# Separate FFN and projection streams merged with attention by share, with PSUM split two banks for scores, two for accumulators, four for dense products

## The chip, the cores and the metric

The kernel runs on the eight NeuronCores of one Trainium2 chip. Each core takes two of the sixteen sequences of the batch and computes them alone; there is no exchange between cores. The metric is the device time of the slowest core, in microseconds (us). A core has TensorE (PE in the profile; PEld are its weight loads), VectorE (DVE), ScalarE (ACT), GpSimd (POOL) and SyncE (SP). In this kernel SP and POOL issue all DMAs; POOL issues those that change the type from float32 to bfloat16.

## What is computed

One decoder layer: a norm, one input projection, two kinds of attention side by side, an output projection, and an FFN.

```python
xn = rms_norm(h, ln1_w)
proj = xn @ w_in                      # 1024 -> 2840, cut into the inputs of both mixers
o_nsa = nsa_mixer(...)                # 8 query heads, 2 KV heads, width 64
o_ret = retention_mixer(...)          # 4 heads, chunks of 128
h = h + concat([o_nsa, o_ret]) @ w_out
hn = rms_norm(h, ln2_w)
h = h + square(relu(hn @ w_up)) @ w_down        # 1024 -> 4096 -> 1024
```

`nsa_mixer` has three branches for each head, mixed by sigmoid gates: attention to 127 compressed key blocks (an MLP makes them from 32 rows each), to the eight best blocks of 64 keys (chosen by the compressed branch's probabilities), and to a window of 256 keys. Queries and keys are normed and rotated. `retention_mixer` is a chunkwise recurrence with decay, a norm per head and a swish gate. x is 16 x 2048 x 1024 float32; the products run in bfloat16.

## The kernel before

The two sequences of a core are cut into chunks of 512 rows (`CH`), eight in all (`NT`). For each chunk three kinds of work are written as lists of steps, each step with a planned cost in us of TensorE:

- `dense_proj(m)`: from the normed and transposed chunk (`T8`) the eight weight tiles of `PROJ_KEYS` (B, C, CK, CV, A, R, E, F) are used in turn. A step `proj` is a product of 8 matmuls (1.71 us planned); `rn` is the product that averages the squares and `rot` the one that turns halves for the rotation (0.22 each); `rv` and `rg` are value and gate products of retention. ScalarE and VectorE empty each product from PSUM, and the next step of the chain reads what they wrote. Together 47 us planned.
- `attention(n)`: for 2 KV groups, the stages c (compressed), w (window), s (selected), 4 heads each; a `score` step fills a PSUM bank, ScalarE's exponential (L950) empties it, and two pieces later a `pv` step multiplies it with the values into an accumulator bank. Between them stand the top-8 selection, mask transposes (`maskT`) and 24 steps of retention (`ret`). 29 to 65 us planned, by the chunk's place in its sequence; 832 scores in all.
- `dense_ffn(n)`: transposes of the attention's output, `wout`, the second norm (`ln`, `T`), then up products (U0 to U7), whose relu (ScalarE) and square (GpSimd) go to `actT`, and down products (D0 to D7). 129 us planned.

`whole()` runs passes it = -1 to 8. In a pass attention(it) is merged with one dense list: `dense(it)` is dense_ffn(it-1) and, after it, dense_proj(it+1). `merged` takes from each list so that the planned costs done stay in proportion, subject to `after` (steps that must come first). So pass -1 has projections alone, pass 0 attention and projections, passes 1 to 6 all three, pass 7 attention and FFN, pass 8 the FFN alone. The one tile `T8` holds the transposed rows of FFN and projections in turn; the norm and transposes of chunk n+2 stand within the last down products of dense_ffn(n).

The merged plan is one order, and all five engines follow it: each engine's program walks through the plan and issues its part of each step, so each engine's queue is in plan order. Semaphores tell of results; a step that waits holds up all that stands behind it on its engine.

PSUM has 8 banks in three rings (`RING`): S (scores, mask transposes, retention) 3, P (accumulators) 2, F (all dense products and their small steps) 3. A ring hands out its banks in turn, and a product first waits until its bank has been emptied (`evac`).

Weights: tiles of 1 MB (bfloat16) go through four slots, `WS[i % 4]`, in order of use. The first use of each tile (chunk 0) comes from the float32 input by a POOL DMA that casts, issued when the tile four places earlier is free (`wfree`). At its `wuse`, SP writes it to `wcache` in DRAM, and all later uses are SP loads from there (L1445). A slot is reused only when it has been read and, if it was cached, written.

At the start SP loads constants and x, POOL loads the first four tiles with its constants between them, and VectorE sets tiles to constant values (L992 to L1007). The step `init` makes PE, ACT and DVE wait for all constants and VectorE's memsets before any norm.

## Time and profile before

| | us |
|---|---|
| median of 3 runs | 2337.07 |
| all three | 2330.33, 2337.07, 2400.68 |
| the profiled execution | 2331.9 |
| its span, slowest core (6) | 2330.4 |
| spans of the eight cores | 2323.4 to 2330.4 |
| mean granted TensorE clock of the cores | 0.916 to 0.919 |

Times in rows are us from the span's start. A busy time is the union of an engine's instructions. The granted clock is that of TensorE as a share of 2.4 GHz; in this trace it is at each moment either 1.0 or 0.5 (1.2 GHz), and the number for a stretch is the mean. An idle time stands in front of the instruction that ended it, with what released it.

### The profile page before, as it was taken

What the parts mean: (1) busy time and instruction counts of PE and PEld (TensorE: products, weight loads), DVE (VectorE), ACT (ScalarE), POOL (GpSimd) and SP (SyncE); (2) the same over time, 40 slices, a digit from 0 to 9 for tenths busy, and PEclk for the clock granted to TensorE, in tenths of its full rate; (3) what the DMA queues carried; (4) which work ended last, traced back from release to release, by engine and by line L of the source; (5) the groups of instructions that cost most, each with busy time, mean ns of one, the idle gap of its engine ahead of it and who ended that gap; (6) DMA issues with size and microseconds to landing.
All of it is one profiled execution on the core that took longest, in us unless ns stands there. A gap on an engine that the chain in (4) does not pass through costs nothing.

```text
span 2330.4 us, 44736 instructions; the slowest of 8 cores (2323.4 to 2330.4 us)
## 1 busy us (share of the span) xinstructions
PE 1925.9 (83%) x13529; PEld 1055.3 (45%) x13776; DVE 1133.7 (49%) x2652; ACT 1038.3 (45%) x2081; POOL 421.1 (18%) x412
## 2 busy tenths in 40 slices
PE   1756769788799878999779977899879987899899
PEld 0424344344455535545344444445445553555444
DVE  5547653356525464354553665346553546533302
ACT  1444443244544555545533354435454455655420
POOL 2020114300232021310213102220113202121041
PEclk9877779898799998999879988999979998999999
DMA  9842559983233522325223432335323352222433
GB/s 166 173 137 73 100 114 186 202 232 126 101 110 128 192 82 92 119 101 191 82 85 133 165 136 83 127 129 174 115 93 127 119 183 73 93 108 92 163 127 127
DMA packets 76689, 300.66 MB, mean 129 GB/s; under 512 B 9488, under 2 KB 31024, under 8 KB 50864
## 3 DMA queue, kind: packets, MB, share of 16 engines
q1 hardware_dynamic: 47376, 269.78, 33.0%
q0 software_dynamic: 29088, 28.01, 9.5%
q8 instruction: 125, 2.05, 0.4%
q14 instruction: 100, 0.82, 0.1%
HBM read 282.21 MB, written 43.57 MB: 140 GB/s over the span
## 4 chain that ended last, share of the span: by engine, by line
PE 64%; DVE 12%; issue 9%; ACT 6%; DMA 5%; POOL 3%; DVEq 1%; ACTq 0%; another core or an unknown queue 0%; POOLq 0%; SPq 0%
PE pb L799 19%; PE pb L783 17%; PE pb L648 5%; PE pb L524 4%; PE pb L687 4%; PE pb L766 3%; PE pb L578 3%; DMA sb_WS<-w_down 3%; PE pb L605 2%; DVE sb_rw L1063 2%; POOL sb_ge L1404 2%; PE pb L506 1%; DVE sb_rw L1071 1%; ACT sb_rows L830 1%; DVE sb_T L1049 1%
## 5 line engine op out<-in xcount | busy, mean ns | idle before, releaser
L950 ACT ACTIVATE sb_PT<-pb 128x512 bf16<-128x512 f32 (+2 forms) x832 | 456.1, 574 | 438.6 <-PE pb L687 169.7
L799 PE MATMUL pb<-sb_WS,sb_actT 128*128 128x512 bf16 x1988 | 473.8, 382 | 28.0 <-DMA sb_WS<-w_down 21.6
L783 PE MATMUL pb<-sb_T,sb_WS 128*128 128x512 bf16 x1997 | 483.4, 387 | 15.6 <-DVE sb_T L1049 12.8
L1427 POOL TENSOR_TENSOR sb_actT<-sb_relu_t 128x512 bf16<-128x512 f32 x256 | 267.3, 1044 | 637.0 <-ACT sb_relu_t L984 615.9
L1324 DVE TENSOR_TENSOR sb_xh<-sb_xh,pb 128x512 f32<-128x512 f32 x256 | 175.0, 687 | 340.2 <-PE pb L799 333.9
L984 ACT ACTIVATE sb_relu_t<-pb 128x512 f32<-128x512 f32 x256 | 152.9, 597 | 332.4 <-PE pb L783 300.3
L783 PEld LDWEIGHTS pb<-sb_T,sb_WS 128*128 128x128 bf16 x2048 | 195.0, 99 | 224.4 <-issue 30.5
L799 PEld LDWEIGHTS pb<-sb_WS,sb_actT 128*128 128x128 bf16 x2048 | 192.3, 98 | 222.7 <-issue 26.9
L524 PE MATMUL pb<-sb_T,sb_WS 128*128 128x512 bf16 x685 | 190.6, 424 | 35.8 <-DVE sb_rw L1063 15.1
L648 PE MATMUL pb<-sb_QT,sb_ksT 128*128 128x512 bf16 (+3 forms) x583 | 193.7, 359 | 16.9 <-ACT sb_QT L959 11.2
L1404 POOL TENSOR_SCALAR sb_ge<-sb_ge 128x512 f32<-128x512 f32 x32 | 61.4, 1920 | 733.6 <-ACT sb_ge L925 733.4
L687 PEld LDWEIGHTS pb<-sb_vs_aug,sb_PT 128*128 128x128 bf16 x2176 | 138.3, 100 | 113.7 <-issue 23.9
L687 PE MATMUL pb<-sb_vs_aug,sb_PT 128*128 128x65 bf16 x2176 | 164.1, 197 | 15.3 <-ACT sb_PT L950 11.9
L578 PE MATMUL pb<-sb_WS,sb_T 128*128 128x512 bf16 x499 | 122.6, 390 | 23.7 <-DVE sb_rw L1063 22.9
L524 PEld LDWEIGHTS pb<-sb_T,sb_WS 128*128 128x128 bf16 x704 | 70.1, 106 | 132.9 <-issue 79.8
L766 PE MATMUL pb<-sb_WS,sb_mT 128*128 128x512 bf16 x486 | 116.4, 390 | 8.6 <-ACT sb_mT L845 4.0
L506 PE MATMUL pb<-sb_ident,sb_rows 128*128 128x128 bf16 x512 | 45.3, 240 | 80.9 <-DVE sb_rows L1038 73.3
L655 PE MATMUL pb<-sb_tri,sb_ident 128*128 128x128 bf16 x512 | 98.8, 227 | 3.6 <-ACT sb_QT L959 2.9
L648 PEld LDWEIGHTS pb<-sb_QT,sb_ksT 128*128 128x128 bf16 x640 | 60.8, 100 | 51.0 <-issue 29.7
L578 PEld LDWEIGHTS pb<-sb_WS,sb_T 128*128 128x128 bf16 x512 | 48.0, 100 | 78.3 <-issue 32.4
L648 PE MATMUL pb<-sb_QT,sb_kwT 128*128 128x384 bf16 (+1 forms) x352 | 74.8, 289 | 10.4 <-DVE sb_kz L1252 6.4
L1049 DVE TENSOR_TENSOR sb_T<-pb,sb_lnw 128x1024 bf16<-128x1024 bf16 x64 | 78.1, 1220 | 8.0 <-PE pb L506 7.3
(183 smaller groups left out, 2490.3 us busy)
## 6 DMA issues: line engine op xcount, KB each, us to landing
sb_WS<-wcache SPq DMA_DIRECT2D x175, 1024.0 KB, 5.3
sb_xr<-x SPq DMA_DIRECT2D x64, 512.0 KB, 3.9
wcache<-sb_WS SPq DMA_DIRECT2D x25, 1024.0 KB, 11.0
out<-sb_xh SPq DMA_DIRECT2D x32, 512.0 KB, 4.1
sb_WS<-w_up POOLq DMA_DIRECT2D x8, 1024.0 KB, 21.9
sb_WS<-w_down POOLq DMA_DIRECT2D x8, 1024.0 KB, 19.1
sb_WS<-w_in POOLq DMA_DIRECT2D x5, 1024.0 KB, 24.8
sb_WS<-wcache SPq DMA_DIRECT2D x7, 560.0 KB, 6.8
```

Of the source, the lines that this page charges most:

```text
L524: mm = pe.matmul(bank[b], w[:, kc, TCOL[name]:TCOL[name] + 128], T8[:, kc, :], start=kc == 0, stop=kc == 7, skip_group_check=True)
L578: mm = pe.matmul(bank[b], T8[:, kc, t * 128:(t + 1) * 128], w[:, kc, :], start=kc == 0, stop=kc == 7, skip_group_check=True)
L648: mm = pe.matmul(bank[b][:, col:col + hi - lo], kmat[:, g, at_ * 128:(at_ + 1) * 128], q[:, lo:hi], start=i == 0, stop=stage == "c", skip_ ...
L687: mm = pe.matmul(o3[:, qs, :], pt[:, c0:c0 + 128], v, start=opening, stop=last, skip_group_check=True)
L766: mm = pe.matmul(bank[b], mT[t % 2][:, kc, :], w[:, kc, :], start=kc == 0, stop=kc == 7, skip_group_check=True)
L783: mm = pe.matmul(bank[b], w[:, kc, fs * 128:(fs + 1) * 128], T8[:, kc, :], start=kc == 0, stop=kc == 7, skip_group_check=True)
L799: mm = pe.matmul(bank[b], actT[p % 2][:, i, t * 128:(t + 1) * 128], w[:, i % 4, nh * 512:(nh + 1) * 512], start=i == 0, stop=i == 7, skip_ ...
L950: act.activation(PT[slot][:, lo:hi], bank[b][:, lo:hi], AF.Exp, scale=0.125).then_inc(*up("act_exp"))
L984: act.activation(relu_t[fs % 2], bank[b], AF.Relu).then_inc(*up("act_up"))
L1324: dve.tensor_tensor(dst, dst, bank[b], ALU.add).then_inc(*up("dve_res"))
L1404: pool.tensor_scalar(ge[t % 2], ge[t % 2], 1.0, 1e18, ALU.add, ALU.min).then_inc(*up("pool_proj"))
L1427: pool.tensor_tensor(actT[p % 2][:, i, :], relu_t[fs % 2], relu_t[fs % 2], ALU.mult).then_inc(*up("pool_up"))
```

## The change

1. `whole()` merges three lists by share: attention(it), dense_ffn(it-1) and dense_proj(it+1) all run through the whole pass. `merged` takes the next step of the list that is least far by its share. A "gap" is a place in a list where it holds back while others go on; attention gets one of 5 at its end.
2. `T8` becomes two tiles, `T8["x"]` and `T8["h"]`. The norm and transposes of chunk m+1 stand at the end of dense_proj(m); those of chunk 0 stand in `opening()`, ahead of `init`, and wait only for ln1's weight, the identity, x and two memsets.
3. `RING`: S 2 banks, P 2, F 4.
4. Weight slots: FFN tiles take slots 0 and 1 in turn, projection tiles 2 and 3 (all four while there is no FFN, chunks 0 and 1). w_down is cut by 1024 rows and 512 columns instead of by 512 rows. Projection tiles are written to the cache at chunk 1 instead of chunk 0 (`stored_at`), so chunk 1 too is loaded with a cast.
5. To make room, `xw` and `ysb` have one buffer instead of two, and the scratch for GpSimd's DMA descriptors is 4096 instead of 8192.
6. In dense_proj `rv` and `rg` steps alternate.
7. Start-up: SP loads ln1's weight and x first; seven memsets move from VectorE to GpSimd, after its fourth weight load, each with a wait for itself; `init` waits for them.
8. The load of c_E has two semaphores by turns, and a wait of GpSimd there is gone.

The core of the diff:

```diff
-    nc = bass.Bass("TRN2", target_bir_lowering=False, dynamic_dma_scratch_size=8192)
+    nc = bass.Bass("TRN2", target_bir_lowering=False, dynamic_dma_scratch_size=4096)
...
     PROJ_KEYS = ("B", "C", "CK", "CV", "A", "R", "E", "F")
-    FFN_KEYS = ("O0", "O1", "U0", "U1", "U2", "U3", "D0", "D1", "U4", "U5", "D2", "D3", "U6", "U7", "D4", "D5",
-                "D6", "D7")
+    FFN_KEYS = ("O0", "O1", "U0", "U1", "U2", "U3", "D00", "D01", "U4", "U5", "D10", "D11", "U6", "U7", "D20",
+                "D21", "D30", "D31")
...
         rows = [sb(f"rows{i}", [128, D], BF16) for i in range(2)]
-        T8 = sb("T8", [128, 8, CH], BF16)
+        T8 = {what: sb("T8" + what, [128, 8, CH], BF16) for what in "xh"}
...
-        RING = {"S": (0, 3), "P": (3, 2), "F": (5, 3)}
+        RING = {"S": (0, 2), "P": (2, 2), "F": (4, 4)}
...
-            return mixed + todo
+            return mixed + todo + [("gap", 5.0)]
...
-                    for fc in (2 * p - 2, 2 * p - 1):
-                        o.append((0.0, ("wuse", (f"D{fc}", n))))
-                    for t in range(4):
-                        for nh in range(2):
+                    for nh in range(2):
+                        key = (f"D{p - 1}{nh}", n)
+                        o.append((0.0, ("wuse", key)))
+                        for t in range(4):
                             o.append((1.71, ("down", n, p - 1, t, nh)))
-                        if p == 4:
-                            o.append((0.0, ("store", n, t)))
-                        if n + 2 < NT:
-                            if p == 3:
-                                if t >= 2:
-                                    o.append((0.5, ("T", n + 2, "x", t - 2)))
-                                o.append((0.0, ("ln", n + 2, "x", t)))
-                            if p == 4 and t < 2:
-                                o.append((0.5, ("T", n + 2, "x", t + 2)))
-                    for fc in (2 * p - 2, 2 * p - 1):
-                        o.append((0.0, ("wfree", (f"D{fc}", n))))
+                            if p == 4 and nh == 1:
+                                o.append((0.0, ("store", n, t)))
+                        o.append((0.0, ("wfree", key)))
             return o
...
-            add(("rv", m, 1), ("rv", m, 2), ("rv", m, 3), ("wfree", ("E", m)), ("wuse", ("F", m)), ("rg", m, 0))
-            add(("rg", m, 1), ("rg2", m, 0), ("rg", m, 2), ("rg2", m, 1), ("rg", m, 3), ("wfree", ("F", m)))
-            add(("rg2", m, 2), ("rg2", m, 3))
+            add(("wuse", ("F", m)), ("rg", m, 0), ("rv", m, 1), ("rg2", m, 0), ("rg", m, 1), ("rv", m, 2))
+            add(("rg2", m, 1), ("rg", m, 2), ("rv", m, 3), ("wfree", ("E", m)), ("rg2", m, 2), ("rg", m, 3))
+            add(("wfree", ("F", m)))
+            if m + 1 < NT:
+                add(("ln", m + 1, "x", 0), ("ln", m + 1, "x", 1))
+                o.append(("gap", 4.0))
+                add(("rg2", m, 3))
+                o.append((0.5, ("T", m + 1, "x", 0)))
+                add(("ln", m + 1, "x", 2))
+                o.append(("gap", 2.0))
+                o.append((0.5, ("T", m + 1, "x", 1)))
+                add(("ln", m + 1, "x", 3))
+                o.append(("gap", 2.0))
+                o.append((0.5, ("T", m + 1, "x", 2)))
+                o.append(("gap", 2.0))
+                o.append((0.5, ("T", m + 1, "x", 3)))
+                o.append(("gap", 3.0))
+            else:
+                add(("rg2", m, 3))
             return o
...
-        def merged(a, f, past):
-            ta = sum(c for c, _ in a)
-            tf = sum(c for c, _ in f if c != "gap")
-            k = tf / ta if ta else 0.0
-            f = [(s * k, None) if c == "gap" else (c, s) for c, s in f]
-            tf = sum(c for c, _ in f)
-            ia = jf = 0
-            da = df = 0.0
-            while ia < len(a) or jf < len(f):
-                can_a = ia < len(a) and (after(a[ia][1]) is None or after(a[ia][1]) in past)
-                can_f = jf < len(f) and (f[jf][1] is None or after(f[jf][1]) is None or after(f[jf][1]) in past)
-                if can_a and (not can_f or da * tf <= df * ta):
-                    c, st = a[ia]
-                    da += c
-                    ia += 1
-                else:
-                    c, st = f[jf]
-                    df += c
-                    jf += 1
+        def merged(streams, past):
+            paid = [sum(c for c, _ in s if c != "gap") for s in streams]
+            total = sum(paid)
+            streams = [[(st * p / total, None) if c == "gap" else (c, st) for c, st in s] for s, p in zip(streams, paid)]
+            full = [sum(c for c, _ in s) for s in streams]
+            done = [0.0] * len(streams)
+            place = [0] * len(streams)
+            while any(place[i] < len(s) for i, s in enumerate(streams)):
+                best = None
+                for i, s in enumerate(streams):
+                    if place[i] < len(s):
+                        st = s[place[i]][1]
+                        if st is None or after(st) is None or after(st) in past:
+                            if best is None or done[i] / full[i] < done[best] / full[best]:
+                                best = i
+                c, st = streams[best][place[best]]
+                done[best] += c
+                place[best] += 1
                 if st is not None:
                     past.add(st)
                     yield st
 
         def whole():
             yield ("load",)
-            yield ("init",)
+            yield ("start",)
+            yield from opening()
             past = set()
             for it in range(-1, NT + 1):
-                yield from merged(attention(it) if 0 <= it < NT else [], dense(it), past)
+                streams = []
+                if it + 1 < NT:
+                    yield ("cs", it + 1)
+                if 0 <= it < NT:
+                    streams.append(attention(it))
+                if it >= 1:
+                    streams.append(dense_ffn(it - 1))
+                if it + 1 < NT:
+                    streams.append(dense_proj(it + 1))
+                yield from merged(streams, past)
             yield ("end",)
 
         plan = list(whole())
+        keys = [st[1] for st in plan if st[0] == "wuse"]
+        item = {k: i for i, k in enumerate(keys)}
+        slot_of = []
+        slot_last = [None] * 4
+        prev_of = {}
+        next_of = {}
+        turns = [0, 0]
+        for i, (kind, n) in enumerate(keys):
+            proj = kind in PROJ_KEYS
+            if proj and n <= 1:
+                at_ = (2, 3, 0, 1)[turns[0] % 4]
+            else:
+                at_ = 2 + turns[0] % 2 if proj else turns[1] % 2
+            turns[0 if proj else 1] += 1
+            slot_of.append(at_)
+            if slot_last[at_] is not None:
+                prev_of[i] = slot_last[at_]
+                next_of[slot_last[at_]] = i
+            slot_last[at_] = i
+
+        def wslot(key, pattern, **kw):
+            return WS[slot_of[item[key]]].rearrange(pattern, **kw)
+
+        def stored_at(kind):
+            return 1 if kind in PROJ_KEYS else 0
+
...
                             pe.wait_ge(*tok["actT", n, p, i])
                         mm = pe.matmul(bank[b], actT[p % 2][:, i, t * 128:(t + 1) * 128],
-                                       w[:, i % 4, nh * 512:(nh + 1) * 512], start=i == 0, stop=i == 7,
+                                       w[:, i, :], start=i == 0, stop=i == 7,
                                        skip_group_check=True)
                     mm.then_inc(*up("pe_down"))
                     tok["down", n, p, t, nh] = b, at("pe_down")
-                    tok["wlast", (f"D{2 * p}", n)] = tok["wlast", (f"D{2 * p + 1}", n)] = at("pe_down")
-                    tok["actT_read", p % 2] = at("pe_down")
+                    tok["wlast", key] = tok["actT_read", p % 2] = at("pe_down")
...
-                    dve.memset(vs_aug, 1.0)
-                    dve.memset(vw_aug, 1.0)
+                    dve.memset(ss, 0.0).then_inc(*up("dve_init"))
+                    tok["init_ln"] = at("dve_init")
+                    evac[:] = [tok["init_ln"]] * 8
+                    dve.memset(kcw, 0.0)
+                    dve.memset(vcw, 0.0)
                     dve.memset(vcmp_aug, 0.0)
                     dve.memset(kcmpT, 0.0)
                     dve.memset(vcmpT, 0.0)
-                    dve.memset(ksT, 0.0)
-                    dve.memset(kwT, 0.0)
-                    dve.memset(QT[64:96, :, :], 0.0)
                     dve.memset(rqx, 0.0)
-                    dve.memset(kcw, 0.0)
-                    dve.memset(vcw, 0.0)
-                    dve.memset(kz, 0.0)
-                    dve.memset(mneg[0], 0.0)
-                    dve.memset(mneg[1], 0.0)
-                    dve.memset(ss, 0.0).then_inc(*up("dve_init"))
+                    dve.memset(kz, 0.0).then_inc(*up("dve_init"))
                     tok["init"] = at("dve_init")
-                    evac[:] = [tok["init"]] * 8
+                elif kind == "start":
...
                     tok["const", 0] = at("const_sw")
                     load(2)
                     load(3)
+                    for dst, value in ((mneg[0], 0.0), (mneg[1], 0.0), (vs_aug, 1.0), (vw_aug, 1.0),
+                                       (ksT[96:128, :, :], 0.0), (kwT[64:128, :, :], 0.0), (QT[64:96, :, :], 0.0)):
+                        pool.memset(dst, value).then_inc(*up("pool_init"))
+                        pool.wait_ge(*at("pool_init"))
...
-                    for dst, src in ((lnw1, lnw1_d), (lnw2, lnw2_d), (qkw, qkw_d), (zeta8, cd["c_zeta8"]),
+                    sp.dma_start(lnw1, lnw1_d).then_inc(*up("lnw_in", 16))
+                    tok["lnw"] = at("lnw_in")
+                    for u in range(2):
+                        r0 = xuse[u][2] * 128
+                        sp.dma_start(xr[u], x_d[0, r0:r0 + 128, :]).then_inc(*up(f"xr_in{u}", 16))
+                        tok["xr", u] = at(f"xr_in{u}")
```

## Rows read from the trace of the kernel before

**Rows 1.** The page: its first lines and part 1.
```profile
span 2330.4 us, 44736 instructions; the slowest of 8 cores (2323.4 to 2330.4 us)
PE 1925.9 (83%) x13529; PEld 1055.3 (45%) x13776; DVE 1133.7 (49%) x2652; ACT 1038.3 (45%) x2081; POOL 421.1 (18%) x412
```

**Rows 2.** Projection stretches: length; busy PE, PEld, DVE, ACT, POOL; PEclk, DMA share, GB/s.
```profile
508.00:604.00 96.00, 71.55 (x521) 41.68 (x527) 54.68 (x120) 51.79 (x106) 12.74 (x8) 0.86 0.38 140
...
1882.00:1982.00 100.00, 77.00 (x575) 45.43 (x583) 53.93 (x117) 55.63 (x112) 12.74 (x8) 0.87 0.31 111
sum 592.00, PE 445.62 PEld 261.08 DVE 331.50 ACT 322.00 POOL 76.51; mean PE 74.27 PEld 43.51 DVE 55.25 ACT 53.67 POOL 12.75
```

**Rows 3.** The same view of the FFN stretches of passes 2 to 6.
```profile
604.00:781.00 177.00, 167.20 (x1209) 90.04 (x1233) 86.03 (x214) 83.85 (x167) 35.88 (x38) 0.97 0.36 127
...
sum 882.00, PE 822.09 PEld 438.94 DVE 419.17 ACT 386.86 POOL 179.80; mean PE 164.42 PEld 87.79 DVE 83.83 ACT 77.37 POOL 35.96
```

**Rows 4.** Waits of PE: us in total, times, longest.
```profile
PE pb L687 <- ACT sb_PT L950: 61.1, 25, 9.0
...
PE pb L578 <- DVE sb_rw L1063: 22.9, 15, 2.9
...
PE pb L799 <- DMA sb_WS<-w_down: 21.6, 3, 10.4
```

**Rows 5.** Timeline, 866 to 872 us: start, length, engine, [idle before <-releaser].
```profile
866.41 0.60 ACT L925 ACTIVATE sb_ge<-pb 128x512 f32<-128x512 f32 x1 [2.00 <-POOL sb_rgw L1412]
871.37 0.38 PE L687 MATMUL pb<-sb_vcmp_aug,sb_PT 128*128 128x65 bf16 x4 [6.56 <-ACT sb_PT L950]
```

**Rows 6.** The view of rows 2, of other stretches.
```profile
134.00:155.00 21.00, 3.26 (x24) 2.16 (x23) 5.45 (x7) 11.71 (x24) 9.87 (x8) 0.63 0.55 160
134.00:303.00 169.00, 106.61 (x815) 64.51 (x825) 106.58 (x292) 79.99 (x172) 27.80 (x24) 0.76 0.40 89
303.00:508.00 205.00, 168.80 (x1136) 90.97 (x1156) 88.00 (x228) 71.67 (x141) 47.75 (x52) 0.89 0.88 185
...
2215.00:2330.00 115.00, 111.28 (x501) 50.16 (x509) 22.03 (x32) 19.11 (x32) 33.25 (x32) 0.99 0.36 128
```

**Rows 7.** The list of DMA issues: count, KB each, us to landing.
```profile
sb_WS<-wcache SPq DMA_DIRECT2D x175, 1024.0 KB, 5.3
...
wcache<-sb_WS SPq DMA_DIRECT2D x25, 1024.0 KB, 11.0
...
sb_WS<-w_up POOLq DMA_DIRECT2D x8, 1024.0 KB, 21.9
...
sb_WS<-w_out POOLq DMA_DIRECT2D x2, 1024.0 KB, 10.3
```

**Rows 8.** Scores and exponentials: timeline at 2175 us; the page, part 5.
```profile
2175.53 0.38 PE L648 MATMUL pb<-sb_QT,sb_ksT 128*128 128x512 bf16 x1
2175.39 1.57 ACT L950 ACTIVATE sb_PT<-pb 128x512 bf16<-128x512 f32 x3 [1.31 <-PE pb L687]
L950 ACT ACTIVATE sb_PT<-pb 128x512 bf16<-128x512 f32 (+2 forms) x832 | 456.1, 574 | 438.6 <-PE pb L687 169.7
```

**Rows 9.** The start: timeline, the longest landing, and GpSimd's kinds of work.
```profile
56.32 1.01 PE L524 MATMUL pb<-sb_T,sb_WS 128*128 128x512 bf16 x2 [1.58 <-DVE sb_T L1049]
7.33 4.33 DVE L998 MEMSET sb_ksT<- 128x5120 bf16 x1 [1.01 <-issue]
11.74 1.30 POOL L1353 DMA_DIRECT2D sb_WS<-cmp_wk  x1
22.20 1.15 POOL L1353 DMA_DIRECT2D sb_WS<-cmp_wv  x1 [9.16 <-issue]
sb_WS<-cmp_wk POOLq DMA_DIRECT2D x1, 1024.0 KB, 29.5
174.95 0.39 POOL L1419 CAST sb_state_bf<-sb_state 128x256 bf16<-128x256 f32 x1 [28.56 <-DVE sb_state L1274]
L1404 POOL TENSOR_SCALAR sb_ge<-sb_ge 128x512 f32<-128x512 f32 x32 | 61.4, 1920 | 733.6 <-ACT sb_ge L925 733.4
```

173 lines of the change are left out of this document (79 added, 94 removed).

## The prediction

> **What bounds the kernel now.** I read the page's first part first. TensorE is busy 1925.9 of 2330.4 us (83%), the other engines at most 49% [rows 1], so the question is where TensorE idles for 404 us and where it works at a low clock. One execution runs ten passes, it = -1 to 8. Pass 1 to pass 6 hold everything: attention of chunk it, FFN of chunk it-1, projections of chunk it+1. The starts of the FFN and projection instructions give their borders, and I had the busy time listed by stretch.
>
> In the projection stretches of passes 1 to 6 TensorE is busy 445.62 of 592 us (75%), at a granted clock of 0.85 to 0.89 (0.86 in the first, 0.87 in the last) [rows 2]. In the FFN stretches of passes 2 to 6 it is busy 822.09 of 882 us (93.2%), at 0.95 to 0.97 [rows 3]. Attention is laid equally thickly over both, so the difference is the projection chains: product, square, mean product, logarithm, exponential, rotation, three VectorE operations, with one product at a time between them. The same shows in the list of what TensorE waited for: first, outside the start-up, the exponential's tile ahead of a PV product, then VectorE's sb_rw at the value projections [rows 4]. One example: at 866 us ScalarE waits 2.00 us for GpSimd's gate product, twice in a row, three attention exponentials stand queued behind it, and TensorE loses 6.56 us [rows 5].
>
> Outside the six passes: pass 0 (134 to 303 us) has neither FFN nor a full engine, 106.61 busy of 169 us at 0.76, its first 21 us nearly empty [rows 6]. The FFN stretch of pass 1 takes 205 us where the others take 176 (882/5), since its weights come as float32 with a cast from GpSimd's queue and are written to the cache; TensorE waited 21.6 us for them [rows 4, 6].
>
> **The change, part by part.** All terms are against the profiled execution's own 2331.9 us (span 2330.4 us, 1.5 around it), which is 5 us under the median of the three runs.
>
> A. Projections are laid among FFN products in passes 1 to 6, and the next chunk has its own T8, so the two no longer have to follow one another. Nothing is computed less. The projection stretches hold 445.62 x 0.865 = 385.5 us of full-clock work. At the clock and fill of the FFN stretches (0.962 and 0.932) that is 385.5 / 0.962 / 0.932 = 430 us, 162 less than 592. What covers the chains is the FFN's 129 us of planned products for 47 us of projection: after each projection product (1.71 planned us) about 8 us of others follow. But rn and rot steps are planned at 0.22 and follow each other after one product, and each GpSimd, VectorE and ScalarE step must still fit into queues of which VectorE's and ScalarE's are 56 and 54% full (331.50 and 322.00 of 592 us) [rows 2]. I take 85%: **-138 us**. Bounds: -162, and -49 (30%) if the waits mostly move. Were the FFN cover gone, the whole 146 us of idle time would stay, as pass 0 shows.
>
> B. FFN weights get two slots instead of a share in four. From the cache this is cheap: one load lands in 5.3 us at the median [rows 7], and its slot is freed a whole tile before it is needed (planned 6.84 us, about 13 us with attention and projections between). Chunk 0 is different. Its 18 tiles come by GpSimd's queue: 10.3 us for w_out, nearly alone, 21.9 for w_up with two or three underway and stores of 11.0 beside them [rows 7]. With two slots the load of tile i+2 starts only when tile i is done and stored, with one other tile to work on. I estimate 14.5 us to landing beside a store and 1 us for issue and handover, between those two rows: 15.5 us a tile, 18 x 15.5 + 10 for the opening = 289 us for pass 1. It takes 301 now, and term A already took 0.85 x (96 - 71.55 x 0.86 / 0.962 / 0.932) = 23 of it. So **+11 us**. Bounds: at 12 us a tile TensorE is the bound, -38; at 20 us a tile the pass takes 370, +92. GpSimd also stands still while it waits for the store, and the FFN squares and ScalarE's next relu, and behind it the exponentials, queue behind that; the upper bound contains it.
>
> C. Scores, mask transposes and retention share two PSUM banks instead of three. A bank is then wanted one use sooner. I took the 976 uses in order (832 scores, 16 mask transposes, 128 of retention) and set each start against the end of the evacuation two uses earlier. 110 of them would come too early, by 141 us in all. The last is the score at 2175.53, the third in 0.67 us, while the three exponentials that empty their banks run from 2175.39 for 1.57 us [rows 8]. 50 of the 141 us lie in passes 0 and 7, where few dense products stand between. Some 32 are bursts like that of 871 us, a wait counted in A. Of the other 109 I take a third, since within a burst a stall makes the next one smaller: **+36 us**. Bounds: 0 and +141.
>
> D. Dense products get four banks. The waits that it can shorten are rot evacuations behind which a product queues, 22.9 us at the value projections [rows 4], mostly counted in A. For pass 0 and the start: **-4 us** (0 to -15).
>
> E. The norms and transposes of chunk 1 move from the head of pass 0 (21 us with 3.26 busy) into the tail of pass -1, with their x loads issued earlier. Most of those 21 us are waits for x and go, but nothing covers the chain of four in the tail (I estimate 7 us, a third of the 21), and the float32 projection weights of chunk 1 now come in pass 0, hidden in a pass of 169 us with a DMA share of 0.40 [rows 6]. I take **-10 us** (0 to -16). Later, these norms sit among attention and FFN steps and cost nothing; uncovered they would cost those 7 us each.
>
> F. The start. The first product begins at 56.32 [rows 9]. It waits now for transposes of rows that start at about 38 us; these move up, but the product still waits for the constants and now also for seven memsets, 19,328 elements a partition, on GpSimd after its fourth weight load. That was issued at 22.20, after 9.16 us in which GpSimd waited for nothing that the profile shows; with half the descriptor scratch I let the wait last, at worst, until the load before it lands, 11.74 + 29.5 = 41.2 us. Memsets of GpSimd of more than one element a partition are not in the trace. VectorE takes 4.33 us for 5120 elements (16 us in all), GpSimd's cast 0.39 us for 256 (29 us), its tensor_scalar 1.92 us for 512 (72 us) [rows 9]. So ready at 40 to 114 us, by the cast and the middle of the issue times 61; fewer stores in the way give about as much back. **0 us** (-16 to +57).
>
> G. Pass 8 has the FFN alone: two slots, tiles of about 7 us, loads of 5.3 plus handover, and the first U tile exposed behind w_out: **+4 us** (0 to +15). The single xw and ysb buffers are each freed before the next of their kind, a chunk row apart: 0. Splitting w_down by column halves keeps bytes and products the same: 0.
>
> Sum: -138 + 11 + 36 - 4 - 10 + 0 + 4 = -101, so 2331.9 - 101 = **2231 us**.
>
> **Rivals.** (1) *Full cover.* A at -162, B at -38, C at +10: 2331.9 - 162 - 38 + 10 - 10 = 2132 us. For it: the FFN stretches keep 93% through the same attention. Against: pass 1 is near its DMA limit (share 0.88) [rows 6]. (2) *Late weights in pass 1.* B at its upper bound, 81 more than my term: 2312 us. For it: 21.9 us loads; against: only one or two would now be underway, and a lone one takes 10.3. (3) *The waits only move.* A at -49 instead of -138: 2320 us. ScalarE's queue is shared, so a projection wait on it stops exponentials wherever it stands [rows 5]. (4) *Two score banks decide: slower.* Without C the sum is 2195; from (2337 - 2195) / 976 = 0.15 us a use the kernel is slower than before, from 0.20 by over 2%. If on two uses in five TensorE stands for a whole exponential (0.574 us mean [rows 8]), that is 0.23 us a use, 224 us: 2419 us. Against: in passes 1 to 6 the median start is 1 to 4 us after the evacuation two uses earlier. (5) *The clock falls with denser work.* At 0.865 throughout instead of about 0.955, the 1925.9 x 0.917 = 1766 us of full-clock work take 193 us more: 2424 us. Against: from 2215 us, 111.28 busy of 115 us and the clock is 0.99 [rows 6]; what stands before low clock in this trace are thin stretches, as 134 to 155 us. The Trainium skill, "TensorE: Matmul & The Clock Gate", on the peak-current limiter, says that dense matmuls on three or more cores of a die bring it to 13/16 of the clock; by that rule the same work would take 2174 us busy, about 325 more than in my sum. The trace disagrees: eight cores run this, and 0.99 was granted in the densest stretch.
>
> **Chances.** Forecast 0.53; (1) 0.15; (2) 0.13; (3) 0.08; (4) 0.08; (5) 0.03. The range 2140 to 2330 leaves out most of (1), (4) and (5). Faster by over 2% (below 2290; 2% is about what a measurement of this kernel can tell from no change): the forecast, (1), and the near ends of (2) and (3), 0.74. Within 2%: the rest of (2) and (3), 0.17. Slower: 0.09.
>
> **What would show it.** A: one stretch a pass, with 90% busy or more and a clock of 0.95; the VectorE sb_rw waits at value projections nearly gone. B: pass 1 between 270 and 310 us, with DMA waits at up and down products of 1 to 4 us each. C: waits of scores and retention products on ScalarE and VectorE grow from some 45 to 80 us. F: first product between 40 and 75 us. The forecast is wrong if passes 2 to 6 stay over 265 us on average (now 276), or if pass 1 exceeds 330 us.

## The result: slower, and the profile after

The changed kernel takes 1.0393 times the time before, 95% interval [1.0305, 1.0481]; its profiled execution took 2416.8 us against 2331.9. The forecast was 2231 us, in a range of 2140 to 2330, so it was wrong by sign. Executions in which the cores of one die had a lower granted clock than the others are slower, and no ratio in this document uses them. First the page:

```profile
span 2415.1 us, 44980 instructions; the slowest of 8 cores (2398.5 to 2415.1 us)
...
PE 1967.3 (81%) x13776; PEld 1056.7 (44%) x13776; DVE 1114.1 (46%) x2645; ACT 1044.6 (43%) x2081; POOL 451.8 (19%) x428
```

TensorE's 1967.3 us busy can't be set against the 1925.9 of [rows 1]: there 247 of the 13776 matmuls have no record. PEld, which is whole in both, is the same. To see where the 85 us are, I took the start of the first matmul of each pass from the timeline, in both kernels:

| stretch | before | after | difference | forecast |
|---|---|---|---|---|
| start to pass 1 | 295.7 | 319.2 | +23.5 | -8 (E, D, 6 of C) |
| pass 1 | 293.1 | 296.0 | +2.9 | -12 (23 of A, B) |
| passes 2 to 6 | 1377.5 | 1409.5 | +32.0 | -92 (-115 of A, 23 of C) |
| pass 7 | 219.4 | 244.8 | +25.4 | +6 (6 of C) |
| pass 8 | 144.6 | 145.7 | +1.1 | +4 (G) |

The differences add up to +84.9, the forecasts to -101 before rounding (C is shared out as its 141 us are, 50 to passes 0 and 7). Passes 2 to 6 average 282 us, where 265 was the line at which I would call the forecast wrong. (The prediction set the border of pass 1 at another instruction, and so had 301 us for it before; by this table's border its 289 us are 281.) Passes 2 to 6 on a core of which nearly all matmuls are recorded, in the view of rows 2; first before (core 3):

```profile
589.00:1966.00 1377.00, 1209.96 (x8663) 657.53 (x8661) 695.64 (x1646) 655.85 (x1315) 242.66 (x231) 0.93 0.37 124
```

and after (core 1), with the passes around them:

```profile
165.00:319.00 154.00, 106.70 (x795) 64.49 (x793) 99.22 (x276) 74.77 (x160) 21.27 (x20) 0.78 0.58 129
319.00:615.00 296.00, 241.44 (x1652) 128.97 (x1651) 141.16 (x332) 122.15 (x244) 63.64 (x62) 0.90 0.73 169
615.00:2025.00 1410.00, 1211.43 (x8636) 653.00 (x8634) 688.71 (x1642) 651.87 (x1299) 243.42 (x227) 0.94 0.33 119
2025.00:2269.00 244.00, 207.27 (x1624) 112.11 (x1623) 86.15 (x248) 118.81 (x226) 36.38 (x37) 0.94 0.27 97
```

Idle time is length less busy time: 167 us before, 199 after. Busy time is the same within 2 us, at a clock of 0.94 against 0.93; TensorE is busy for 86% of the stretch, where 90 was foretold. So neither part of term A came: the idle time did not shrink, and the work did not get faster. What TensorE waited for (us in total, times, longest):

```profile
PE pb L708 <- DVE sb_sctmp L1224: 46.8, 19, 6.9
PE pb L669 <- ACT sb_PT L972: 46.1, 65, 5.6
...
PE pb L545 <- POOL sb_QT L1408: 45.8, 1, 45.8
PE pb L804 <- DVE sb_T8h L1068: 33.1, 7, 7.3
PE pb L787 <- DMA sb_WS<-wcache: 33.0, 7, 5.8
...
PE pb L626 <- DMA sb_WS<-wcache: 17.0, 4, 7.1
...
PE pb L599 <- DVE sb_rw L1082: 4.5, 3, 1.6
```

The wait at the value projections did nearly go: 4.5 us where it was 22.9 [rows 4]; how much of that is interleaving, e2 and e15 show below. New in the list are the output projection (L787) and the compression MLP (L626), which wait for weight tiles from the cache, 33.0 and 17.0 us; nothing waited for the cache before. The first up product (L804) waits for the second norm's transposes, 33.1 us; before, that was

```profile
PE pb L783 <- DVE sb_T L1049: 12.8, 8, 2.0
```

The score products (L669) wait for the exponential 65 times, 46.1 us; the PV products' wait for it, 61.1 us before [rows 4], has shrunk to 7.1. (L708's 46.8 us for the scores of the selection are an old wait in another size, 29.9 before.)

For the idle time of passes 2 to 6 I put each idle stretch of TensorE down to the step of the plan that it stands before. The same for eight of the experiments below (us), each on a core with nearly all matmuls recorded. The heads give the banks for scores and for dense products in these passes, and whether FFN and projections are interleaved:

| idle before | before | e2 | after | e1 | e4 | e6 | e15 | e5 | e7 | e11 |
|---|---|---|---|---|---|---|---|---|---|---|
| banks; interleaved | 3, 3; no | 2, 4; no | 2, 4; yes | 3, 3; yes | 2, 4; no | 2, 4; no | 2, 4; no | 2, 4; yes | 2, 4; yes | 3, 3; yes |
| projection steps | 61.8 | 38.5 | 32.3 | 67.2 | 69.6 | 40.4 | 41.1 | 14.1 | 15.0 | 58.8 |
| scores, mask transposes, retention | 26.1 | 82.9 | 55.8 | 20.8 | 51.4 | 50.6 | 50.6 | 70.6 | 68.0 | 24.4 |
| PV | 63.6 | 28.1 | 27.2 | 16.8 | 17.5 | 18.3 | 17.7 | 21.0 | 19.8 | 16.3 |
| wout | 2.8 | 1.9 | 26.4 | 36.2 | 1.6 | 0.9 | 0.9 | 2.5 | 5.1 | 16.9 |
| up and down | 7.7 | 7.7 | 40.2 | 28.6 | 15.6 | 10.5 | 10.5 | 14.5 | 14.1 | 12.4 |
| transposes | 5.0 | 1.7 | 16.7 | 14.7 | 24.4 | 23.5 | 24.4 | 21.2 | 21.4 | 12.2 |
| sum | 167.0 | 160.9 | 198.6 | 184.3 | 180.2 | 144.4 | 145.1 | 143.9 | 143.4 | 141.0 |

The row of the projections can't be read as the work of interleaving alone. With the banks of the change and nothing else (e2) it falls from 61.8 to 38.5 us, and the row of the scores rises from 26.1 to 82.9. With the banks of before, the interleaved kernels e1 and e11 have 67.2 and 58.8 us there, about as much as before. So how the banks are split moves the waits from one product to another. And the sum is 141 to 145 us, interleaved or not, in the five kernels (e6, e15, e5, e7, e11) that have the second `T8` and are rid of most of the waits at the borders, which come next.

How a weight tile comes late, at the border from pass 2 to 3 (timeline, the issues of SP and the products of TensorE):

```profile
898.85 1.89 PE L820 MATMUL pb<-sb_WS,sb_actT 128*128 128x512 bf16 x8
899.23 5.92 SPq L1517 DMA_DIRECT2D out<-sb_xh  x4
...
901.20 1.89 PE L820 MATMUL pb<-sb_WS,sb_actT 128*128 128x512 bf16 x8
...
905.31 1.83 SPq L1468 DMA_DIRECT2D sb_WS<-wcache  x1
...
907.81 1.89 PE L787 MATMUL pb<-sb_WS,sb_mT 128*128 128x512 bf16 x8
...
915.31 3.57 PE L787 MATMUL pb<-sb_WS,sb_mT 128*128 128x512 bf16 x8 [5.61 <-DMA sb_WS<-wcache]
```

The last down product (L820) ends at 903.1, and with it the last w_down tile. Its slot takes the second w_out tile; SP is still issuing output stores until 905.15, so that load goes out at 905.31. TensorE is through with its product of the first tile at 909.7 and stands for 5.61 us until 915.31. This load took 9.8 us from issue to landing, where the median of the loads from the cache is 5.4. The compression MLP has the same: the tiles of B and C fill both projection slots until the last product that needs them, and the loads of the next tiles can only be issued then, 8.05 us before the MLP begins:

```profile
1831.58 1.26 SPq L1468 DMA_DIRECT2D sb_WS<-wcache  x3
...
1839.63 2.63 PE L626 MATMUL pb<-sb_kcw,sb_WS 128*128 128x64 bf16 x21 [5.61 <-DMA sb_WS<-wcache]
```

The start, on GpSimd's queue and TensorE:

```profile
21.06 1.03 POOL L1397 DMA_DIRECT2D sb_QT<-c_cmask  x1 [10.93 <-issue]
...
39.38 1.16 POOL L1372 DMA_DIRECT2D sb_WS<-cmp_wk  x1 [14.77 <-issue]
51.36 1.15 POOL L1372 DMA_DIRECT2D sb_WS<-cmp_wv  x1 [10.82 <-issue]
52.50 0.98 POOL L1408 MEMSET sb_mneg<- 128x384 bf16 x2
...
57.55 4.36 POOL L1408 MEMSET sb_ksT<- 32x5120 bf16 x1
...
64.80 5.21 POOL L1408 MEMSET sb_QT<- 32x6144 bf16 x1
```

```profile
70.79 2.72 PE L545 MATMUL pb<-sb_T8x,sb_WS 128*128 128x512 bf16 x6 [45.80 <-POOL sb_QT L1408]
```

GpSimd issues the fourth weight tile at 51.36, before at 22.20 [rows 9]; the memsets run from there to 70.01, and the first product begins at 70.79 instead of 56.32 [rows 9].

### The profile page after: what moved, and what is told of

Its sections match the earlier page's. It is cut to its first block, busy times and chain, and to the rows that moved or that the text cites. A ratio compares the mean times of both kernels' runs of the same rounds, so it can differ in the third digit from the quotient of the medians.

```text
span 2415.1 us, 44980 instructions; the slowest of 8 cores (2398.5 to 2415.1 us)
## 1 busy us (share of the span) xinstructions
PE 1967.3 (81%) x13776; PEld 1056.7 (44%) x13776; DVE 1114.1 (46%) x2645; ACT 1044.6 (43%) x2081; POOL 451.8 (19%) x428
## 4 chain that ended last, share of the span: by engine, by line
PE 59%; DVE 14%; issue 10%; DMA 7%; ACT 7%; POOL 2%; DVEq 1%; ACTq 0%; SPq 0%; POOLq 0%
PE pb L804 17%; PE pb L820 15%; PE pb L669 6%; PE pb L545 4%; DMA sb_WS<-wcache 4%; PE pb L599 3%; PE pb L708 3%; PE pb L787 3%; PE pb L626 2%; ACT sb_PT L972 2%; DMA sb_WS<-w_down 2%; DVE sb_rw L1082 1%; DVE sb_rw L1090 1%; ACT sb_rows L852 1%; DVE sb_T8h L1068 1%
## 5 line engine op out<-in xcount | busy, mean ns | idle before, releaser
L804 PE MATMUL pb<-sb_T8h,sb_WS 128*128 128x512 bf16 x2048 | 508.3, 396 | 42.5 <-DVE sb_T8h L1068 33.1
L820 PE MATMUL pb<-sb_WS,sb_actT 128*128 128x512 bf16 x2048 | 485.9, 383 | 29.9 <-DMA sb_WS<-w_down 12.2
L804 PEld LDWEIGHTS pb<-sb_T8h,sb_WS 128*128 128x128 bf16 x2048 | 197.7, 101 | 262.7 <-issue 77.2
L820 PEld LDWEIGHTS pb<-sb_WS,sb_actT 128*128 128x128 bf16 x2048 | 192.4, 98 | 234.8 <-issue 41.2
L669 PE MATMUL pb<-sb_QT,sb_ksT 128*128 128x512 bf16 (+3 forms) x640 | 212.7, 357 | 61.6 <-ACT sb_PT L972 37.8
L545 PE MATMUL pb<-sb_T8x,sb_WS 128*128 128x512 bf16 x704 | 191.9, 422 | 67.5 <-POOL sb_QT L1408 45.8
L708 PEld LDWEIGHTS pb<-sb_vs_aug,sb_PT 128*128 128x128 bf16 x2176 | 134.6, 99 | 91.9 <-issue 9.5
L708 PE MATMUL pb<-sb_vs_aug,sb_PT 128*128 128x65 bf16 x2176 | 161.8, 195 | 1.2 <-ACT sb_PT L972 1.1
L787 PE MATMUL pb<-sb_WS,sb_mT 128*128 128x512 bf16 x512 | 128.8, 406 | 35.2 <-DMA sb_WS<-wcache 33.0
L545 PEld LDWEIGHTS pb<-sb_T8x,sb_WS 128*128 128x128 bf16 x704 | 71.3, 106 | 164.8 <-issue 108.9
L599 PE MATMUL pb<-sb_WS,sb_T8x 128*128 128x512 bf16 x512 | 120.1, 379 | 4.5 <-DVE sb_rw L1082 4.5
L669 PEld LDWEIGHTS pb<-sb_QT,sb_ksT 128*128 128x128 bf16 x640 | 60.2, 99 | 95.4 <-issue 77.7
L878 ACT ACTIVATE sb_sqb<-pb 128x512 bf16<-128x512 f32 x56 | 33.4, 597 | 149.1 <-PE pb L545 149.0
L787 PEld LDWEIGHTS pb<-sb_WS,sb_mT 128*128 128x128 bf16 x512 | 50.9, 103 | 99.2 <-issue 52.0
L669 PE MATMUL pb<-sb_QT,sb_kwT 128*128 128x384 bf16 (+1 forms) x352 | 74.6, 289 | 23.5 <-DVE sb_innb L1280 15.4
L1442 POOL CAST sb_state_bf<-sb_state 128x256 bf16<-128x256 f32 x32 | 12.7, 396 | 427.1 <-DVE sb_state L1293 427.1
## 6 DMA issues: line engine op xcount, KB each, us to landing
sb_WS<-w_in POOLq DMA_DIRECT2D x10, 1024.0 KB, 19.5
sb_WS<-w_up POOLq DMA_DIRECT2D x8, 1024.0 KB, 12.4
```

The costliest lines, as they stand in the source:

```text
L545: mm = pe.matmul(bank[b], w[:, kc, TCOL[name]:TCOL[name] + 128], T8["x"][:, kc, :], start=kc == 0, stop=kc == 7, skip_group_check=True)
L599: mm = pe.matmul(bank[b], T8["x"][:, kc, t * 128:(t + 1) * 128], w[:, kc, :], start=kc == 0, stop=kc == 7, skip_group_check=True)
L669: mm = pe.matmul(bank[b][:, col:col + hi - lo], kmat[:, g, at_ * 128:(at_ + 1) * 128], q[:, lo:hi], start=i == 0, stop=stage == "c", skip_ ...
L708: mm = pe.matmul(o3[:, qs, :], pt[:, c0:c0 + 128], v, start=opening, stop=last, skip_group_check=True)
L787: mm = pe.matmul(bank[b], mT[t % 2][:, kc, :], w[:, kc, :], start=kc == 0, stop=kc == 7, skip_group_check=True)
L804: mm = pe.matmul(bank[b], w[:, kc, fs * 128:(fs + 1) * 128], T8["h"][:, kc, :], start=kc == 0, stop=kc == 7, skip_group_check=True)
```

## The experiments

Fifteen kernels. The ratio is always to the kernel before on the same chip, and different kernels ran on different chips; "the best version" is e7.

**e14: the changed kernel again.** Unaltered, for a narrower baseline.

> The changed kernel once more, unaltered, so that it stands beside the version without interleaving on one chip. If the three gaps are worth something only together, the gap ahead of the compression tiles alone (which gave 1.030) is a small gain over 1.036 to 1.039 here, some 15 to 20 us; if the separate measurement is the cause, this run too gives about 1.031.

Measured: 1.043 [1.0391, 1.0469]. I use it with 1.0393 as the baseline for what follows. Its slowest core took 1412 us for passes 2 to 6 and 304 for pass 1 (1410 and 296 above), so some 8 us in pass 1 are no more than what two executions of one kernel differ by.

**e3: the seven memsets back on VectorE.**

```diff
-                        pool.memset(dst, value).then_inc(*up("pool_init"))
-                        pool.wait_ge(*at("pool_init"))
...
+                        dve.memset(dst, value).then_inc(*up("pool_init"))
```

> The changed kernel with its seven memsets on VectorE again, behind the others; the small descriptor scratch stays. The first product starts at 70.8 us in the changed kernel, of which 17.5 us are the memsets on GpSimd after its fourth weight load at 51.4. Start theory: the product starts at about 40 us (constants landed) and the time falls by 15 to 25 us, less than the 30 us won, since the compression weights, issued at 39.4 and 51.4, are then waited for. Rival: GpSimd's late loads alone set the start of the compression products, so the time falls by under 5 us.

Measured: 1.0300 [1.0282, 1.0319]. The first product begins at 41.2 us instead of 70.8, and pass 1 at 292.8, 26 us earlier. 12 us of that are lost behind it: passes 1 to 8 take 2107.9 us against 2096.0, and w_out waits for the cache 43.9 us instead of 33.0. Left are 14 us by the two profiled executions (2402.5 and 2416.8), 22 to 30 by the ratios: the start theory, and more than the rival's 5 us.

**e1 and e2: the PSUM banks alone.** e1 is the changed kernel with the banks of before; e2 is the kernel before with the banks of the change.

```diff
-        RING = {"S": (0, 2), "P": (2, 2), "F": (4, 4)}
+        RING = {"S": (0, 3), "P": (3, 2), "F": (5, 3)}
```

> The changed kernel with the PSUM rings of before: three banks for scores, two for accumulators, three for dense products. Theory 'two score banks': the waits of score products on the exponential (46.1 us in the changed kernel), on innb (17.9), on the mask rows (12.5) and on kz shrink to about 35 us together, and the time falls by 35 to 55 us, to about 2370. Rival 'two weight slots and the norm chain': these waits are only what stands behind others, the time moves by less than 12 us, and three dense banks could even cost some.

> The kernel before with the new rings alone (2, 2, 4). Theory 'two score banks': slower than before by 30 to 60 us (my term C was 36, its upper bound 141), most of it in the pass with attention and FFN alone and in pass 0. Rival: the fourth dense bank gives back what the third score bank gave, within 12 us of before.

Measured: e1 1.0311 [1.0288, 1.0333]. e2 has only two times that can be compared, 2339.66 and 2340.19 us, and so no interval; before took 2327.78 to 2331.21 on that chip, so some 10 us less. The waits of TensorE in e1, then in e2:

```profile
PE pb L787 <- DMA sb_WS<-wcache: 32.4, 7, 7.3
...
PE pb L545 <- DVE sb_kcmpT L1185: 19.5, 7, 4.2
PE pb L708 <- ACT sb_PT L972: 18.6, 12, 4.4
...
PE pb L669 <- ACT sb_PT L972: 1.4, 3, 0.8
```

```profile
PE pb L648 <- ACT sb_PT L950: 76.2, 56, 8.7
...
PE pb L687 <- ACT sb_PT L950: 15.6, 12, 3.6
...
PE pb L578 <- DVE sb_rw L1063: 10.5, 7, 2.4
```

In e2 the scores wait 76.2 us for the exponential and the PV products 15.6 instead of 61.1 [rows 4]: TensorE waits for the same exponential, one instruction sooner, and two thirds of the new wait replace an old one. In e1, with a third bank, the scores' wait falls from 46.1 to 1.4 us and that of the PV products rises only from 7.1 to 18.6; but the projection products (L545) now wait 19.5 us for VectorE to empty a dense bank. And the four dense banks of e2 halve the wait at the value projections by themselves, 10.5 us where it was 22.9 [rows 4].

In pass 7, which has attention and FFN only, little is replaced: 223.7 us in e1 against 244.8 after, 237.2 in e2 against 219.4 before. Pass 1 goes the other way, 308.2 in e1 against 296.0, and 285.5 in e2 against 293.1 on the slowest cores (by the median of the cores 5 and 8 us, which e14 does not set clearly apart from noise). So two banks for scores cost 18 to 21 us in pass 7, and four for dense products seem to give some of that back in pass 1. By the whole time, e1 lies between its two theories (19 to 28 us less), and e2 within the 12 us of its rival.

**e4: the interleaving undone.** FFN and projections follow one another in one list; slots, banks and start are those of the change.

```diff
-                if it >= 1:
-                    streams.append(dense_ffn(it - 1))
-                if it + 1 < NT:
-                    streams.append(dense_proj(it + 1))
+                d = []
+                if it >= 1:
+                    d += [("gap", 3.0)] + dense_ffn(it - 1)
+                if it + 1 < NT:
+                    d += dense_proj(it + 1)
+                streams.append(d)
```

> The changed kernel with one dense list again, FFN and then projections, merged with attention; rings, slots, both T8 tiles and the start stay as changed. If laying the projections among the FFN products saves what term A said (138 us) and other parts of the change give it back, this kernel is 80 to 140 us slower than the changed one, 2500 or more. If the interleaving is worth little, it stays within 25 us of 2417. If the interleaving itself costs, it is faster than 2390.

Measured: 1.0458 [1.0432, 1.0483]. So interleaving is not what makes the changed kernel slow: without it the ratio is higher by 7 to 15 us, a difference that the intervals leave open (1.0432 to 1.0483 here, 1.0391 to 1.0469 in e14). Pass 1 takes 334.0 us here against 296.0 after, since two FFN slots are then all that pass 1's casts have while nothing else runs (TensorE waits 23.9 us for w_up and 23.5 for w_down, 3.8 and 12.2 after); passes 2 to 6 take 1391 against 1410.

**e6: one list, and the four slots in turn.**

```diff
-            proj = kind in PROJ_KEYS
-            if proj and n <= 1:
-                at_ = (2, 3, 0, 1)[turns[0] % 4]
-            else:
-                at_ = 2 + turns[0] % 2 if proj else turns[1] % 2
+            at_ = i % 4
```

> The one-list kernel (FFN, then projections) with all four weight slots shared in order of use, as in the kernel before. Against the one-list kernel with two and two slots (ratio 1.0458) it shows what the split of the slots costs: by the slot theory 60 to 75 us less, 47 of them in pass 1, so about 2365, ratio 1.015. Rival: the slots cost under 20 us and something else in the changed resources (score banks, norms at the tail) costs the rest; then it stays above 1.035.

Measured: 1.0107 [1.0092, 1.0123]. Against e4 that is 3.5%, 82 us, for the slots alone, somewhat more than the 60 to 75 expected. It is what the split into two and two costs when nothing is laid in to cover it: in the table of idle times the projections' waits fall from 69.6 to 40.4 us, and pass 1 from 334.0 to 296.8. The interleaved kernel with four shared slots was not run; there only the gaps show what the split costs.

**e5: the change with three gaps.** The streams stay separate. Each gap lets the other streams run on while a tile is loaded or a chain ends: 8 ahead of the first w_out product, 5 more behind the last transpose of the second norm, 7 ahead of the compression MLP.

```diff
+            o.append(("gap", 8.0))
             for t in range(4):
                 if t == 0:
                     o.append((0.0, ("wuse", ("O0", n))))
...
             o.append((0.5, ("T", n, "h", 3)))
+            o.append(("gap", 5.0))
...
             add(("wfree", ("B", m)), ("wfree", ("C", m)), ("gate2", m))
+            o.append(("gap", 7.0))
             add(("wuse", ("CK", m)), ("cmp1", m, 0), ("wfree", ("CK", m)))
```

> The changed kernel with three more gaps in its lists: 8 planned us ahead of the first w_out product, 5 behind the last transpose of the second norm, 7 ahead of the key compression. Nothing is computed less; other streams' steps fill the gaps. Theory 'new waits at the slot handovers and the norm chain': TensorE's idle time on w_out weights (33 us in all passes), on T8h (33) and on the compression weights (17) falls by two thirds, and the time by 35 to 55 us, to about 2370. Rival 'the wait only moves on': an idle time of the same size appears ahead of other steps, and the time changes by less than 15 us.

Measured: 1.0011 [0.9994, 1.0029], 85 to 98 us less than the changed kernel, about twice what was expected. Three lines of the plan give back nearly the whole loss. Its waits:

```profile
PE pb L672 <- ACT sb_PT L975: 53.2, 63, 6.6
...
PE pb L807 <- DVE sb_T8h L1071: 5.8, 2, 4.2
...
PE pb L790 <- DMA sb_WS<-wcache: 6.4, 2, 4.0
```

```profile
618.00:1953.00 1335.00, 1191.10 (x8631) 649.00 (x8631) 679.73 (x1638) 650.00 (x1299) 241.97 (x227) 0.95 0.36 126
```

w_out waits for the cache 6.4 us instead of 33.0, the compression MLP not at all, the first up product 5.8 instead of 33.1: 71 us less for the three. In passes 2 to 6 idle time falls from 199 to 144 us and busy time from 1211 to 1191. Pass 7 falls from 244.8 to 227.7.

**e9, e10, e13, e12: the gaps one by one.** e9 has that of w_out alone, e10 that of the norm, e13 that of the compression MLP, e12 the first and the last.

> The changed kernel with one gap alone: 8 planned us ahead of the first w_out product. All three gaps together took 84 us (2417 to 2333) where 35 to 55 were expected. Theory 'FFN slots': the two FFN slots are both held by the last down tiles, the w_out tiles can load only behind them, and this gap alone covers that; it brings half or more of the 84 us, 40 to 60. Rival 'norm chain': under 25 us here, and the larger part with the gap behind the norm.

> The changed kernel with one gap alone: 5 planned us behind the last transpose of the second norm, ahead of the first up product. TensorE idled 33 us for T8h in the changed kernel. Norm-chain theory: 25 to 40 us less. FFN-slots theory: 10 to 20 us less, and what is left of the 84 is the gap ahead of w_out.

> The changed kernel with the gap ahead of the key compression alone. If the three gaps add up, 84 = 50 (w_out) + 0 (norm) + 34, it is about 34 us faster than the changed kernel, ratio 1.025. If a gap pays only once the wait ahead of it is gone, it is within 15 us of the changed kernel, ratio 1.033 or more.

> The changed kernel with two gaps: 8 planned us ahead of w_out and 7 ahead of the key compression, none behind the norm. With the first gap alone TensorE's idle time on w_out weights in passes 2 to 6 fell from 26 to 2 us, but that on compression weights rose from 10 to 24: both projection slots are held by B and C until the last kvg product, and the compression tile loads behind them. Slot theory: the second gap takes these 24 us, so about 2345 to 2355, ratio 1.005 to 1.010, and the rest to 1.001 is the norm gap. Rival: it moves on again, to the up products, and the ratio stays above 1.014.

Measured: e9 1.0183 [1.0165, 1.0202], e10 1.0379 [1.0361, 1.0398], e13 1.0300 [1.0279, 1.0320], e12 1.0104 [1.0076, 1.0132]. Against e14's 1.043 the single gaps give 0.025, 0.005 and 0.013, together 0.043; all three at once (e5) give 0.042. With 1.0393 as the baseline they are 0.021, 0.001 and 0.009, together 0.032, and e5 gives 0.038. So w_out's handover is the dearest, 49 to 58 us. The totals agree, but the single shares do not stand by themselves. The norm's gap alone is worth 3 to 12 us, where the norm-chain theory had 25 to 40 and the other 10 to 20, and against 1.0393 that is not clear of noise. Behind the two others it takes the ratio from 1.0104 to 1.0011, 22 us, and the intervals do not touch. In e12 the first up product still has nearly all of its wait, which is 5.8 us in e5:

```profile
PE pb L806 <- DVE sb_T8h L1070: 26.8, 8, 7.3
```

One gap alone also leaves its neighbours worse: in e9

```profile
PE pb L627 <- DMA sb_WS<-wcache: 26.6, 5, 6.8
...
PE pb L788 <- DMA sb_WS<-wcache: 5.8, 2, 3.7
```

w_out's wait is down from 33.0 to 5.8 us, while that of the compression MLP is up from 17.0 to 26.6.

**e8: the kernel before with the new start alone.** The opening ahead of `init`, memsets on VectorE, scratch left at 8192.

```diff
             yield ("load",)
+            yield ("start",)
+            for t in range(4):
+                yield ("ln", 0, "x", t)
+                if t >= 1:
+                    yield ("T", 0, "x", t - 1)
+            yield ("T", 0, "x", 3)
             yield ("init",)
```

> The kernel before with the new opening alone: x and the first norm's weight are loaded first, the norm and transposes of chunk 0 run before the wait for the constants; memsets stay on VectorE, the descriptor scratch stays at 8192. The first product starts at 56.3 us now and could start at 36 to 42. Theory: all of it is won, 12 to 18 us, about 2315. Rival: the compression weights, landing at 41 and 52 us, and the four loads behind them are what pass -1 waits for, then it is under 6 us.

Measured: 0.9961 [0.9949, 0.9973], so 9 us, between the 12 to 18 of the theory and the 6 of the rival. The first product begins at 48.3 us instead of 56.3. The new start is a gain, where GpSimd isn't given the memsets and keeps its scratch of 8192.

**e7: what pays, together.** e5, with e3's memsets, and three score banks and three dense ones in passes 0 and 7.

```diff
...
+                if kind == "rings":
+                    three = st[1] in (0, NT - 1)
+                    RING["S"] = [0, 1, 4] if three else [0, 1]
+                    RING["F"] = [5, 6, 7] if three else [4, 5, 6, 7]
```

> The changed kernel with the three gaps, its memsets on VectorE, and three score banks in pass 0 and pass 7 (two in the others). If the costs add up: start -17, gaps -35 to -55, rings -25 in these two passes, so 2320 to 2340, level with before. If the waits move on, 2370.

Measured: 0.9776 [0.9742, 0.9810], 2275.6 us profiled: faster than both kernels, by 1.9 to 2.6%. That is 45 us better than the 2320 that the expectation had at best, since the gaps are worth twice what it took them for. The start to pass 1 takes 286.9 us instead of 319.3 in e5, pass 7 210.0 instead of 227.7.

**e11: e7 with three score banks in all passes but 1.**

> The kernel with gaps, memsets on VectorE and rings by pass (ratio 0.9776), with three score banks and three dense ones in every pass but pass 1. It still idled 64 us at scores and retention in passes 2 to 6. Bank theory: half of that is won, 15 to 30 us, ratio about 0.968. Rival: the third dense bank is worth as much there, since in the changed kernel three score banks took only 11 us off these passes and the projections' idle time rose from 22 to 59; then it is within 8 us.

Measured: 0.9785 [0.9763, 0.9806], the same. In the middle passes the split of the banks is worth nothing either way: by the table the wait before scores falls from 68.0 to 24.4 us, that before projections rises from 15.0 to 58.8, and the sums are 143 and 141.

**e15: e7 without interleaving.** One list, as in e4, and slots in turn, as in e6; start and banks of e7, and not the three gaps.

> The best version (gaps, VectorE memsets at the start, three score banks in passes 0 and 7) with the interleaving taken out alone: one dense list a pass, FFN first and projections behind it, its tiles taking the four slots in turn, without the three gaps that the separate slots called for. Theory: with the handovers hidden, interleaving is worth the projection idle it covers, some 40 us in passes 2 to 6, so this run gives 0.99 to 1.00. Rival: interleaving is worth nothing here and the gain of the best version over before comes from the start and the banks: then it stays within 10 us of the best version, 0.976 to 0.982.

Measured: 0.9851 [0.9831, 0.9870]. Interleaving, with the slots and gaps that go with it, is worth 0.0075, 17 us, between what the two theories had; against e11, which ran on the same chip, 0.0066. Where they come from stands in the windows of passes 2 to 6, e7 (core 4) and e15 (core 3):

```profile
568.00:1902.00 1334.00, 1190.59 (x8634) 649.07 (x8633) 680.00 (x1639) 649.66 (x1300) 242.69 (x227) 0.95 0.36 126
```

```profile
580.00:1932.00 1352.00, 1206.91 (x8632) 660.50 (x8630) 673.41 (x1639) 646.49 (x1295) 238.70 (x227) 0.93 0.35 123
```

e7 is idle for 143 us, e15 for 145. By the table of idle times interleaving does cover 26 us of projection waits (41.1 to 15.0), and 17 come back before score products (50.6 to 68.0), 4 at w_out and 4 at up and down products. The 16 us between the two are busy time, 1190.59 against 1206.91, at 0.95 against 0.93 of the clock.

e15 also shows what is not interleaving. Its passes 2 to 6 take 1356 us on the slowest core, 22 less than before; e7's take 1336, another 20 less. The first 22 us are nearly all there in e6 too (1358), and e2 and e8, the banks and the start alone, have some 3 us each (1375 and 1374). The rest may come from what else e6 and e15 share with the change, as the second `T8` and the alternating `rv` and `rg`; that was not taken apart.

## Why the prediction was wrong

**A, the step that failed: "I take 85%: -138 us".** The step says that laying projections among FFN products covers their waits and raises the clock, and that what is covered is saved. Interleaving was worth about 17 us (e7 against e15), and passes 2 to 6 became 32 us longer instead of 92 shorter. Of the mechanism only a part came: at equal banks, and with the handovers hidden, interleaving covers 26 us of the projections' waits (41.1 to 15.0). The rest of the fall from 61.8 goes with the fourth dense bank (38.5 in e2), which I had mostly counted in A. The step to the time failed in three ways. (a) It took the FFN stretches' 93% of busy time as what a mixed stretch gets; e7 has 89%. Of the 26 us covered, 24 came back before other products, 17 of them before scores, and e7 and e15 idle equally long. (b) It took 445.62 x (1 - 0.865 / 0.962) = 45 us from a higher clock. After the change busy time in passes 2 to 6 is 1211 us as before; in e7 against e15 it is 16 less. (c) It priced no wait made by the change. There are two at weight tiles, 33.0 + 17.0 us, and the chain of the second norm, 33.1 where it was 12.8. The gaps, which hide these three, take 85 to 98 us off the time. My bound of -49 left them out as well. (A slip in the reading did no harm: the 404 us of idle time that I began with hold the 247 matmuls without a record. On core 3, where none is missing, it is 381 us, the projection stretches are busy for 452 of 592 us and the FFN stretches for 831 of 882; A's -162 becomes -160.)

**B: "its slot is freed a whole tile before it is needed" is the premise that failed.** It holds where tiles are used one after another. It doesn't where two tiles are held at once: the last two w_down tiles, and B with C. I looked at the median landing of 5.3 us [rows 7] and at the planned length of a tile, and not at each border for who holds both slots. For pass 1 I had 289 us, 270 to 310, which is 281 by the table's border; it took 296.0. So +2.9 us against a forecast of -12, and that it lies within the range that I named owes something to the border.

**C: right in kind, mis-sized in place.** I had +36 us, and a growth of the waits of scores and retention products from some 45 to 80. By the table's way of counting, over the whole execution, they grew from 54 to 108 us. But in passes 2 to 6 it replaces waits at PV and projection products, and costs nothing (e7 and e11). What stays is in pass 7, where I had 6 of the 25 us, and in pass 0 (146.2 us in e1 against 154.0). In pass 7 e1 puts the banks at 21 us; the gaps alone take 17 (e5), both together 35 (e7), to below the time before.

**D:** -4 for four dense banks; e1 and e2 have 8 to 12 in pass 1 on the slowest cores, hardly clear of noise. In passes 2 to 6 these banks took 23 us off the projections' waits, and the waits at scores and PV products together grew by 21 (e2).

**E:** -10 for the moved norms. The 21 us at the head of pass 0 [rows 6] are gone, but the transposes in the tail of pass -1 wait 6.45 + 6.07 + 1.79 = 14 us, where I estimated 7, and pass 0 got 16 us more idle time before scores. From the first product to pass 1 it is 248.4 us against 239.4: none of the -10 was seen.

**F:** 0 for the start, first product between 40 and 75. It came at 70.8, +14.5 us, inside the bounds. Of the two parts, the memsets took 17.5 us, and the issue of the fourth tile came at 51.4, later than the 41.2 that I called the worst.

**G:** +4 for pass 8; +1.1.

**The rivals.** The third, that the waits only move, is the nearest in kind, at 2320 us and 0.08: e7 against e15, and e11 against e7, show waits that move. It was sized as the loss of a gain and not as new waits, so it ended on the wrong side of before. The fourth had the right side, but for another reason: two score banks don't decide, since e1 gives back only some 20 to 28 us. The fifth fell: the clock rose, to 0.927 at the median of the cores from 0.917. The Trainium skill, "TensorE: Matmul & The Clock Gate", on the peak-current limiter, has 13/16 for dense matmuls on three or more cores of a die; by that rule it would have been about 0.81. The trace disagrees: 0.98 was granted after the change in pass 8, where TensorE was busy for 131 of 146 us while all eight cores ran. The first and the second weren't seen. The 0.09 for slower came from adding up banks and clock alone. A change that gives each stream its own two slots and its own tile has a handover at each border, and I had no case for them.

## What to carry to other kernels

Before slots are split between streams, go through each border and ask which tiles are held together and when the next load can start; a load that is issued when the last holder ends is on the path (5.4 us at the median here, 9.8 in the example). A hole in a stream that the scheduler may fill (here three entries in a list) hides it. Don't judge such a hole by itself: the one behind the norm was worth 3 to 12 us alone and 22 behind the two others. Idle time that an interleaving covers is not yet time saved: where the engines that feed TensorE are shared, see whether the same wait appears before the next consumer, and look at the sum of the idle time before crediting one row of it. And take a bundle apart: this one held a gain at the start (9 us), one by interleaving (17 us) and some 20 us in the middle passes that were not traced to a part, under losses of over 100 (85 to 98 at the three borders, and the memsets and the banks in pass 7).
